# A decoder layer on 8 cores: row tiles turned by transposing DMAs instead of identity products, and the first x blocks in quarters

**Profiler page.** How to read it: one execution, slowest core, us unless ns; L and a number is a source line. 1 busy time by engine, 2 the same in 40 slices (tenths; PEclk the granted TensorE clock), 3 DMA queues, 4 the chain that set the end, 5 groups by cost and what they waited for, 6 DMA issues and landing times.

```text
span 877.3 us, 16168 instructions; the slowest of 8 cores (871.5 to 877.3 us)
## 1 busy us (share of the span) xinstructions
PE 827.7 (94%) x5014; PEld 438.7 (50%) x5091; DVE 554.2 (63%) x959; ACT 342.1 (39%) x787; POOL 211.1 (24%) x266
## 2 busy tenths in 40 slices
PE   3699999899999999999999999999999999999994
PEld 1245555555554555555545445454454645455442
DVE  3564355777678688757566656666565635666675
ACT  2463466465545664331212111121211134555644
POOL 1000446465631112110202002010000000365554
PEclk9689999999999999999999999999999999999998
DMA  7960617455748612312512516115056052011112
GB/s 178 248 149 8 129 49 157 86 146 98 178 102 166 138 49 77 93 49 50 96 49 47 110 38 137 56 31 114 25 109 109 1 97 49 25 73 50 71 78 96
DMA packets 19155, 79.15 MB, mean 90 GB/s; under 512 B 2802, under 2 KB 3570, under 8 KB 14978
## 3 DMA queue, kind: packets, MB, share of 16 engines
q0 software_dynamic: 4608, 29.91, 20.2%
q1 hardware_dynamic: 14466, 48.21, 18.2%
HBM read 94.97 MB, written 13.08 MB: 123 GB/s over the span
## 4 chain that ended last, share of the span: by engine, by line
PE 80%; DVE 7%; issue 4%; ACT 4%; DMA 3%; POOL 2%; DVEq 0%; POOLq 0%; ACTq 0%; SPq 0%
PE psum L364 75%; DMA arena<-xT 2%; PE psum L585 1%; PE psum L406 1%; DMA arena<-w_in 1%; DVE arena L1209 1%; PE psum L378 1%; ACT arena L842 1%; DVE arena L1197 1%; DVE psum L1099 1%; DVE arena L1100 1%; DVE arena L1095 1%; ACT arena L907 0%; DVE arena L1024 0%; DVE psum L1096 0%
## 5 line engine op out<-in xcount | busy, mean ns | idle before, releaser
L364 PE MATMUL psum<-arena 128*128 128x512 bf16 (+5 forms) x4278 | 773.1, 337 | 13.0 <-DVE arena L1100 4.2
L364 PEld LDWEIGHTS psum<-arena 128*128 128x128 bf16 x4354 | 386.3, 98 | 367.9 <-issue 18.6
L932 ACT ACTIVATE arena<-psum 128x512 f32<-128x512 f32 (+2 forms) x160 | 81.7, 515 | 292.8 <-PE psum L364 266.7
L1197 DVE TENSOR_TENSOR arena<-arena,psum 128x512 f32<-128x512 f32 x240 | 159.8, 685 | 37.5 <-PE psum L364 36.2
L1234 DVE TENSOR_TENSOR arena<-arena,psum 128x512 bf16<-128x512 f32 (+2 forms) x160 | 92.0, 583 | 125.7 <-ACT arena L932 123.7
L1470 POOL DMA_DIRECT2D arena<-w_down x8 | 4.3, 537 | 282.1 <-DVE arena L1189 152.9
L907 ACT ACTIVATE arena<-arena 128x1024 bf16<-128x1024 f32 x44 | 46.3, 1052 | 39.1 <-POOL arena L1538 29.4
L1538 POOL TENSOR_TENSOR arena<-arena 128x512 f32<-128x512 f32 (+1 forms) x36 | 44.8, 1267 | 14.3 <-DVE arena L1307 14.3
L1209 DVE SCALAR_TENSOR_TENSOR arena<-arena 128x1024 bf16<-128x1024 f32 x30 | 40.9, 1363 | 7.1 <-POOL arena L1489 4.7
L918 ACT ACTIVATE arena<-psum 128x1024 bf16<-128x1024 bf16 x30 | 30.4, 1018 | 23.4 <-PE psum L585 23.4
L1024 DVE SCALAR_TENSOR_TENSOR arena<-arena 128x512 bf16<-128x512 f32 (+3 forms) x64 | 31.9, 569 | 7.4 <-ACT arena L714 7.4
(11 more groups left out here) (204 smaller groups left out, 610.0 us busy)
## 6 DMA issues: line engine op xcount, KB each, us to landing
arena<-w_up POOLq DMA_DIRECT2D x8, 1024.0 KB, 13.1
arena<-w_down POOLq DMA_DIRECT2D x8, 1024.0 KB, 11.0
arena<-sC SPq DMA_DIRECT2D x16, 512.0 KB, 3.6
yT<-arena SPq DMA_DIRECT2D x14, 512.0 KB, 2.6
arena<-xT SPq DMA_DIRECT2D x6, 1024.0 KB, 9.8
arena<-xR SPq DMA_DIRECT2D x3, 2048.0 KB, 11.8
arena<-gscr SPq DMA_DIRECT2D x16, 256.0 KB, 4.5
sCo<-arena SPq DMA_DIRECT2D x8, 512.0 KB, 2.7
```

The source lines that it names most:

```text
L364: inst = pe.matmul(out, l, r, start=(i == 0), stop=(i == len(pairs) - 1))
L932: act.activation(out=rtmp[i % 2][:, 0:n], in_=Pf(banks.of('up', fb, fc, tb))[:, 0:n], func=AF.Relu).then_inc(*ACT.up('relu', i))
L1197: dve.tensor_tensor(out=xr(t)[:, hs], in0=xr(t)[:, hs], in1=Pf(banks.of(*key, t, half)), op=ALU.add).then_inc(*DVE.up('out', *key, t, half))
```

**Starting point.**

- time before, median of 3 runs: 876.48 us (876.23 to 876.67)
- profiled execution: its time, and the span of its slowest core: 878.86 us, 877.3 us
- busy PE / DVE / ACT / POOL in the span: 827.7 / 554.2 / 342.1 / 211.1 us
- chain that ended last: PE 80%, DVE 7%, issue 4%, ACT 4%, DMA 3%, POOL 2%
- L585, the identity products (8 for each of 30 tiles): 240 of 219 ns, busy 18.3 us
- L918, ScalarE's copies out of PSUM: 30 of 1018 ns, busy 30.4 us
- stretch 300 to 325 us (product with w_out by rows): PE, ACT busy: 24.79, 17.13 us of 25
- stretch 275 to 300 us: mean busy share of the DMA engines: 0.96
- stretch 750 to 800 us (last w_down, gate by rows): PE, ACT busy, DMA share: 47.72, 25.97 us of 50, 0.13

**Reference program.**

```python
def rmsnorm(x, g):
    xf = x.astype(jnp.float32)
    y = xf * lax.rsqrt(jnp.mean(xf * xf, axis=-1, keepdims=True) + EPS)
    return (y * g.astype(jnp.float32)).astype(x.dtype)

h = rmsnorm(x, norm_mix)
z = h @ w_in                      # q, k, v, o, gates of the mLSTM heads; B, C, u of the convolution
...                               # chunkwise mLSTM -> hm, short convolution -> yc
mix = jnp.concatenate([hm.astype(x.dtype), yc.astype(x.dtype)], axis=-1) @ w_out
x = x + mix
hf = jax.nn.relu(rmsnorm(x, norm_mlp) @ w_up)
x = x + (hf * hf) @ w_down
gate = jax.nn.sigmoid((rmsnorm(x, norm_ple) @ w_ple_gate).astype(f32))
x = x + (gate * (p @ w_ple_proj).astype(f32)).astype(x.dtype)
y = rmsnorm(x, norm_final)
```

**Patch.** The 8 identity products and the PSUM copy of each of the 30 row tiles are replaced by one DMA that ScalarE issues, from xn to hT, with transposition (256 KB, bf16). TensorE waits for the DMA's semaphore where it waited for the copy; VectorE waits for it before it writes the same xn buffer again. x of blocks 0 and 1 comes in four DMAs instead of two; ScalarE squares each quarter, VectorE adds its two rows into one, and four fp32 products with ones take them. The loads of wq and wk wait for the second quarter where they waited for the first half.

```diff
@@ -341,10 +341,10 @@
             k = {}
             for n in ['pe', 'act', 'dve', 'pool']:
                 k[n] = Count(n, tab)
-            for n in (['xa%d' % t for t in range(NB)] + ['xb%d' % t for t in range(NB)] + ['r%d' % t for t in range(NB)]
+            for n in (['xc0', 'xc1', 'xd0', 'xd1'] + ['xa%d' % t for t in range(NB)] + ['xb%d' % t for t in range(NB)] + ['r%d' % t for t in range(NB)]
                       + ['y%d' % t for t in range(NB)] + ['wc%d' % t for t in range(4)] + ['gbc%d' % t for t in range(2)]
                       + ['gb%d' % j for j in (1, 2, 3)] + ['cst', 'wg', 'wq0', 'wq1', 'wk0', 'wk1', 'wv', 'wog', 'gscr', 'dscr', 'dbc0', 'dbc1', 'smp', 'scopy', 'out_m', 'out_s',
-                         'out_p', 'out_cv', 'wo0', 'wo1', 'wu0', 'wu1', 'wd0', 'wd1', 'sC0', 'sC1', 'sU0', 'sU1', 'sCo0', 'sCo1', 'wgp', 'wpp', 'pT']):
+                         'out_p', 'out_cv', 'wo0', 'wo1', 'wu0', 'wu1', 'wd0', 'wd1', 'sC0', 'sC1', 'sU0', 'sU1', 'sCo0', 'sCo1', 'wgp', 'wpp', 'pT'] + ['tr%d' % t for t in range(4)]):
                 k[n] = Count(n, tab, 16)
             for n in k:
                 k[n].sem = sems.get(n)
@@ -373,9 +373,11 @@
 
             def ones0(tb):
                 b = bank('front', ACT, 'ones', 0, tb)
-                for half in range(2):
-                    pe.wait_ge(*DVE.at('ss', 0, tb, half))
-                    inst = pe.matmul(Pf(b)[:, 0:WIDTH[tb]], ones_f, nacc0[half][:, 0:WIDTH[tb]], start=(half == 0), stop=(half == 1))
+                parts = 4 if tb < 2 else 2
+                for i in range(parts):
+                    pe.wait_ge(*DVE.at('ss', 0, tb, i))
+                    src = sq0[:, 2 * i, 0:WIDTH[tb]] if tb < 2 else nacc0[i][:, 0:WIDTH[tb]]
+                    inst = pe.matmul(Pf(b)[:, 0:WIDTH[tb]], ones_f, src, start=(i == 0), stop=(i == parts - 1))
                 inst.then_inc(*PE.up('ones', 0, tb))
 
             def gates(tb):
@@ -578,12 +580,9 @@
                     b = bank('all', DVE, 'op', 4, fo)
                     group(Pf(b)[:, 0:144], [(wo[:, fo // 4, kc, (fo % 4) * 128:(fo % 4 + 1) * 128], mixT[:, kc, cols(4)]) for kc in range(8)], 'op', 4, fo)
 
-            def turned(j, t):
-                b = bank('all', ACT, 'tr', j, t)
-                pe.wait_ge(*DVE.at('xn', j, t))
-                for kc in range(8):
-                    inst = pe.transpose(out=Pb(b)[:, kc * 128:(kc + 1) * 128], in_=xn[t % 2][:, kc * 128:(kc + 1) * 128], identity=identb)
-                inst.then_inc(*PE.up('tr', j, t))
+            def turned(j, ts):
+                for t in ts:
+                    pe.wait_ge(*k['tr%d' % (t % 4)].at('t', j, t))
 
             def ones4(j):
                 ones('all', j, 4, nacc, (POOL if j < 2 else DVE).at('ss', j, 4))
@@ -594,7 +593,10 @@
                     if tb == (UP7[0] if fb == 7 else 0) and fc == 0:
                         pe.wait_ge(*k['wu%d' % (fb % 2)].at('wu', fb))
                     if fb == 0 and fc == 0:
-                        pe.wait_ge(*(ACT.at('hR', 1, rows(tb)[-1]) if tb < 4 else DVE.at('h', 1, 4, 7)))
+                        if tb < 4:
+                            turned(1, rows(tb))
+                        else:
+                            pe.wait_ge(*DVE.at('h', 1, 4, 7))
                     group(Pf(b)[:, 0:WIDTH[tb]], [(wu[fb % 2][:, kc, fc * 128:(fc + 1) * 128], hT[:, kc, cols(tb)]) for kc in range(8)],
                           'up', fb, fc, tb)
 
@@ -628,11 +630,7 @@
                 out_rows(t)
                 if t == 1:
                     back(NT - 1)
-                if t >= 2:
-                    turned(1, t - 2)
             up(0, 0)
-            turned(1, 13)
-            turned(1, 14)
             up(0, 1)
             up(0, 2)
             up(0, 3)
@@ -670,7 +668,7 @@
                 for half in range(2):
                     b = bank('all', DVE, 'pr', t, half)
                     group(Pf(b), [(pTb[:, kc, tok(t)], wpp[:, kc, half * 512:half * 512 + 512]) for kc in range(2)], 'pr', t, half)
-                pe.wait_ge(*ACT.at('hR', 2, t))
+                turned(2, [t])
                 for half in range(2):
                     b = bank('all', ACT, 'gr', t, half)
                     group(Pf(b), [(hT[:, kc, tok(t)], wgp[:, kc, half * 512:half * 512 + 512]) for kc in range(8)], 'gr', t, half)
@@ -687,14 +685,10 @@
             for s in range(NR + 2):
                 if s < NR:
                     down_rows([6, 7], s)
-                    if s >= 1:
-                        turned(2, s - 1)
                     if s == 1:
                         down_last([6, 7])
                 if s >= 2:
                     gate_rows(s - 2)
-                if s == NR:
-                    turned(2, s - 1)
                 if s == 2:
                     ones4(2)
                 if s in (4, 5, 6, 7):
@@ -716,9 +710,15 @@
 
             def squares0(tb, halves=(0, 1)):
                 n = WIDTH[tb]
+                if tb < 2:
+                    if tb == 1:
+                        act.wait_ge(*PE.at('ones', 0, 0))
+                    for i in range(4):
+                        act.wait_ge(*k['x%s%d' % ('abcd'[i], tb)].at('x'))
+                        act.activation(out=sq0[:, i * 2:i * 2 + 2, 0:n], in_=xb(tb)[:, i * 2:i * 2 + 2, :], func=AF.Square).then_inc(*ACT.up('sq0', tb, i))
+                    return
                 for half in halves:
-                    if tb > 0:
-                        act.wait_ge(*DVE.at('ss', 0, tb - 1, half))
+                    act.wait_ge(*(PE.at('ones', 0, 1) if tb == 2 else DVE.at('ss', 0, tb - 1, half)))
                     act.wait_ge(*k['x%s%d' % ('ab'[half], tb)].at('x'))
                     act.activation(out=sq0[:, half * 4:half * 4 + 4, 0:n], in_=xb(tb)[:, half * 4:half * 4 + 4, :],
                                    func=AF.Square).then_inc(*ACT.up('sq0', tb, half))
@@ -914,10 +914,11 @@
                 act.activation(out=rsr[:, 0, t:t + 1], in_=svr[:, 0, t:t + 1], func=AF.Exp, scale=-0.5).then_inc(*ACT.up('rr', t))
 
             def moved(j, t):
-                act.wait_ge(*PE.at('tr', j, t))
-                act.activation(out=hT[:, :, tok(t)], in_=Pb(banks.of('tr', j, t)).rearrange("p (k t) -> p k t", k=8),
-                               func=AF.Copy).then_inc(*ACT.up('out', 'tr', j, t))
-                ACT.table['act', ('hR', j, t)] = ACT.n
+                n = 'tr%d' % (t % 4)
+                if (j, t) >= (1, 4):
+                    act.wait_ge(*k[n].now())
+                act.wait_ge(*DVE.at('xn', j, t))
+                act.dma_start(out=hT[:, :, tok(t)], in_=xn[t % 2], transpose=True).then_inc(*k[n].up('t', j, t))
 
             nrelu = [0]
 
@@ -932,13 +933,12 @@
                     act.activation(out=rtmp[i % 2][:, 0:n], in_=Pf(banks.of('up', fb, fc, tb))[:, 0:n], func=AF.Relu).then_inc(*ACT.up('relu', i))
 
             for t in range(NR):
-                if t >= 2:
-                    moved(1, t - 2)
                 square_rows(1, t)
                 rs_rows(t)
+                if t >= 1:
+                    moved(1, t - 1)
             act.wait_ge(*k['out_p'].at('p'))
             relu(0, 0)
-            moved(1, 13)
             moved(1, 14)
             relu(0, 1)
             relu(0, 2)
@@ -973,10 +973,10 @@
                 act.activation(out=tht[i % 2][:, 0:n], in_=Pf(banks.of(*key))[:, 0:n], func=AF.Tanh, scale=0.5).then_inc(*ACT.up('out', *key))
 
             for s in range(NR):
+                if s >= 1:
+                    moved(2, s - 1)
                 if s >= 3:
                     square_rows(3, s - 3)
-                if s >= 1:
-                    moved(2, s - 1)
                 square_rows(2, s)
                 if s == 1:
                     act.wait_ge(*k['wpp'].at('w'))
@@ -996,8 +996,8 @@
                         square4(3, fo)
                 if s == 10:
                     rs4(3)
+            moved(2, 14)
             gate(512, 'gr', 13, 0)
-            moved(2, 14)
             gate(512, 'gr', 13, 1)
             square_rows(3, 12)
             gate(512, 'gr', 14, 0)
@@ -1027,11 +1027,16 @@
 
             def sums0(tb):
                 n = WIDTH[tb]
+                if tb < 2:
+                    for i in range(4):
+                        dve.wait_ge(*ACT.at('sq0', tb, i))
+                        dve.tensor_tensor(out=sq0[:, 2 * i, 0:n], in0=sq0[:, 2 * i, 0:n], in1=sq0[:, 2 * i + 1, 0:n], op=ALU.add).then_inc(*DVE.up('ss', 0, tb, i))
+                    return
                 for half in range(2):
                     o = half * 4
                     dve.wait_ge(*ACT.at('sq0', tb, half))
                     step(dve.tensor_tensor(out=sq0[:, o:o + 2, 0:n], in0=sq0[:, o:o + 2, 0:n], in1=sq0[:, o + 2:o + 4, 0:n], op=ALU.add))
-                    if tb > 0 and half == 0:
+                    if tb > 2 and half == 0:
                         dve.wait_ge(*PE.at('ones', 0, tb - 1))
```

(20 more changed lines are left out.)

**Outcome.** Run time went up by 1.5%.

| | before | changed |
|---|---|---|
| ratio of the times, 95% interval | 1 | 1.0152 (1.0127 to 1.0176) |
| time, median of 4 runs | 876.36 us | 907.29 us |
| profiled execution: its time, span of its slowest core | 878.86, 877.3 us | 889.11, 887.6 us |
| busy PE / DVE / ACT in the span | 827.7 / 554.2 / 342.1 us | 831.7 / 556.8 / 316.2 us |
| mean granted TensorE clock of that core | 0.984 | 0.974 |

The kernel became 1.5% slower, about 13 us. Two of the four runs of the changed kernel (924.7 and 999.5 us) had one die at a lower clock, as runs of the kernel before have too, so the ratio leaves them out and rests on the other two, of 889.1 and 889.9 us.

What follows compares the result with a forecast made beforehand. TensorE was taken to bound both stretches where rows are turned. The sum: 876.5 - 13.5 (identity products) - 1.5 (quarters) + 4 (late first tiles) + 1 (last tile) = 866.5 us, range 859 to 886.

Steps and rivals of the forecast that it cites:

- Thirty identity products of 0.45 us leave TensorE's chain, 13.5 us: Both stretches where rows are turned: removing 30 turned tiles, 0.45 us each, gains 13.5 us if DMAs are never awaited.
- The quarters save 1.5 us: At the front, chain from block 1's landing: shorter squares and sums, less two extra pieces, save about 1.5 us.
- The first tiles land late behind the loads, 4 us: Up to 300 us, DMA engines 0.96 busy: VectorE waits for xn, TensorE for its banks, 4 us lost.
- The last tile's DMA costs 1 us: At the end, the last tile's path, product and copy, becomes a DMA's: 1 us more.
- Thirty issues for thirty copies on ScalarE, at no price, as no row showed one: On ScalarE: 30 copies of 1.0 us go, 30 issues come, whose price no row shows.
- The strongest way to slower, near 890 us: the transposition itself is slow, or holds ScalarE's queue: First stretch: tiles cost 5.4 us against 3.9, 15 tiles add 22 us, second gains 7; near 890 us; slower 0.29.

**Why the prediction was wrong.**

It forecast 866.5 us, faster, with a range of 859 to 886 us; the changed kernel took 889 to 890 us against 876.4 us, a ratio of 1.0152.

**The main cause** is the place of the first transposing DMAs. They are issued at 280 and 288 us, while a w_down load (until 291.0 us), a w_up load (until 298.8 us) and loads of the state still keep the 16 DMA engines busy (share 1.00 from 283 to 297 us). A tile is 256 KB in 1056 packets of 250 bytes, the weights come in packets of 6.5 KB on average, and the first tile lands 20.4 us after its issue where a tile on free engines lands after 3.1 us. xn has two buffers, so VectorE stood for 16.4 us, TensorE for 6.3 us, and TensorE came back at 0.51 of its clock. With tiles 0 to 3 turned by TensorE as before and the other 26 by DMA, the kernel is at 1.0013 of the time before; with the DMAs for all 15 tiles ahead of w_up and nothing else of the change it is at 1.0108. A plain copy of the same bytes in runs of 256 bytes waits just as long there (21.3 us), so the late landing is not the transposition's, though with the plain copy the kernel is at 1.0061, not 1.0108. No run moved the loads, gave xn more buffers or used larger packets.

In the Trainium skill, "DMA: Bandwidth & Descriptors", section "Queues, rings and completion order", says that each DMA engine takes turns between the queues that have work, packet by packet. The traces agree: from 290 to 296 us the queues of the weights, of the state and of the transposing DMAs passed 103, 103 and 104 packets, at 0.81, 0.36 and 0.03 MB, and with the plain copy 107, 105 and 107. Of the 1056 packets of a tile about a hundred pass in these 6 us, and most of the rest when the loads have ended. Why no packet of the first tile passed in the 8 us before is not shown.

Point by point:

- *Thirty identity products of 0.45 us leave TensorE's chain, 13.5 us.* They did leave it, but the term is right only where TensorE is the limit. In the row stage it is: by subtraction (1.0013 for 26 tiles with the quarters, less 1.0043 for the quarters and 1.0017 for the gate tiles) the 11 later row tiles bring about 0.47%, 4 us, an estimate near 11 x 0.45 = 5 us. In the trace of the kernel with 26 tiles by DMA, from the first row tile's square to the last relu, 4.6 us less pass than before, 0.6 of them up to the first relu. Ahead of the gate it isn't. With DMAs there alone the kernel was at 1.0017 and the stage as long as before, and with ScalarE issuing the DMA behind the square of the finished tile at 0.9985, 1.3 us gained of 6.75. There TensorE was busy 47.7 of 50 us before, but a loop of the other engines stood right behind: gated addition on VectorE, GpSimd's addition, ScalarE's square, GpSimd's scale factor, VectorE's scaling, the next gated addition. In steps without extra work it lasted 7.93 to 7.96 us before the change already, and 8.48 to 8.50 us in the changed kernel, against 36 x 0.2155 = 7.8 us of products (16 x 0.2155 is the chain's 3.45 us), 8.2 us with the identity products. This is the second wrong step: half of the gain was counted in a stage that could not give it.
- *The quarters save 1.5 us.* Wrong in sign: alone they cost 0.43% (0.24 to 0.63), some 4 us. I took squares, sums and products as the chain. They do come over 2 us earlier, but the projections of q then wait for wq, whose loads land after 9.4 us in place of 8.4 us beside four smaller x loads, and x of block 1, wk and x of block 2 are each issued when the load before has landed. The products of block 1 start no earlier (32.6 us against 32.6 to 33.0 us), so nothing is gained. The step that failed is this chain; where most of the 4 us is lost stays open, as only 1.4 us shows in a stage, the one ahead of the gate (139.2 against 137.8 us), whose program is unchanged.
- *The first tiles land late behind the loads, 4 us.* The mechanism was named and its size missed by three. I had the row that says it: a w_up load of 21.4 us in that stretch. The 4 us were worked out from no row, and I left out that VectorE comes out of its wait with a backlog and TensorE with half a clock, which made the row stage 12.2 us longer (57.0 to 69.2 us on core 0). This is the step that turned a gain into a loss.
- *The last tile's DMA costs 1 us.* TensorE waited 2.1 us for it (0.5 us for the copy before), and its last 16 products took 5.2 us at a mean clock of 0.68 where they took 3.6 us.
- *Thirty issues for thirty copies on ScalarE, at no price, as no row showed one.* An issue took 1.23 us on free engines, little more than the 1.02 us copy, so nothing was gained on ScalarE; behind the loads 5.7 and 11.0 us.
- *The strongest way to slower, near 890 us: the transposition itself is slow, or holds ScalarE's queue.* That the time is nearly this number is luck: I had let every tile cost 5.4 us, and the first two landed after 20.4 and 13.6 us while the median was 3.1 us. With the first four tiles turned by TensorE, 12 us of 13 came back. The queue of ScalarE was held, but for the first tiles alone.

**What to carry to other kernels.**

Before a small-packet DMA takes the place of engine work, look at the DMA share at the time of its *first* issues, not at the mean: a median landing of 3.1 us hid one of 20.4 us. Keep the engine's way for the tiles that fall under a bulk load, or move the load (which no run here did). And before counting freed TensorE time as gain, follow the loop of the other engines once round: if it takes as long as TensorE's step, nothing is won, and each small hole may cost clock as well.

**What the runs showed of the hardware.**

- Issue and landing of the transposing DMA of 128 x 1024 bf16, SBUF to SBUF: issue 1.23 us on ScalarE's queue, landing 3.1 us, 1056 packets; the plain copy in runs of 256 bytes 0.60 us, 2.9 us, 1040 packets (15600 for 15). With full DMA engines both land after about 20 us, but only the transposing one also blocks the issuing queue (up to 11 us against 0.68 us). The Trainium skill, "Advanced Engine Details and Errata", section "X-Bar Transpose (TRN2)", says that transposing DMAs are as fast as regular ones. The landing agrees with that on free engines (3.1 and 2.9 us), and these runs add that the issue is not.
- The same pause of TensorE can cost clock or not. Ahead of the gate, in the changed kernel and in the one with DMAs ahead of the gate alone, TensorE is held twice within 4 us (0.73 and 2.40 us) and is busy 6.87 of 10 us. On the slowest core of the changed kernel the next stretch (first fence; L364 alone) had a clock of 0.80, on one core of the other (second fence) 1.00:

```profile
766.00:776.00 10.00, 6.87 (x42) 3.36 (x40) 0.86 0.26 79
776.00:786.00 10.00, 10.00 (x53) 4.81 (x52) 0.80 0.27 80
```

```profile
754.00:764.00 10.00, 6.87 (x46) 3.61 (x45) 1.00 0.30 93
764.00:774.00 10.00, 10.00 (x62) 5.09 (x61) 1.00 0.27 81
```
